# The second half of x on ScalarE's DMA queue, ahead of the constants, in an encoder layer on 8 cores

## The chip, the cores and the metric
The kernel runs as one program on the 8 cores of one Trainium2 chip, every core with its own 32 of the 256 tokens and with all weights. There is no exchange between cores. The metric is the device time in microseconds of the slowest core; lower is better.

## The reference
One encoder layer: a layer norm of the input, one mixer of 12 dilated and 4 differential attention heads, an output projection with residual and layer norm, then product-key experts (each token picks 16 of 16,384 experts in each of 8 heads), and a last layer norm.

```python
h = layer_norm(x, ln_emb_g, ln_emb_b)                     # x: 256 x 2048 f32
mix = hybrid_mixer(h, w_in, ..., w_out)                   # q, k, v of 16 heads, attention, @ w_out
h = layer_norm(ALPHA * h + mix, ln1_g, ln1_b)
q = h @ w_query                                           # scores against sub_keys, two top-16, one top-16
u = expert_u[idx]; a = g * gelu(einsum(u, h))             # 128 rows of u and of v for each token
y = einsum(a, expert_v[idx])
out = layer_norm(ALPHA * h + y, ln2_g, ln2_b)
```

## The kernel before, in words
Each core holds x in `h`, 128 partitions by 2 blocks of 2048 float32 (1 MiB a block, rows of 8 KB). Its block 0 holds the core's own tokens first. All weights are streamed in tiles of 1 MiB through `ring`, 16 slots deep, by SyncE (SP) alone. Tile by tile the order is `w_k_rot` and `w_q` in turn (the first 8 tiles, "FRONT"), then `w_k` and `w_q`, 16 tiles of `w_v`, 16 of `w_out`, and 16 of `w_query`. From tile 16 on SP waits, before each load, until TensorE has used the tile that stood in that slot (`wait_used`, the counters `k_used` and `w_used`). Behind the weights GpSimd gathers 32 rows of `peer_u` and 32 of `peer_v` per partition with indirect transfers, 1 MiB each.

The start is written out by hand, engine by engine:
- SP issues block 0 of x, block 1 of x (line 485, semaphores `x_in[0]` and `x_in[1]`), and then the weight tiles (line 351 is the load helper).
- ScalarE (ACT) issues three small transfers: `cst` (constants with rotary tables and the gains and biases of the first norm, 128 rows of 784 bytes), `own_mask` (32 rows of 1 KB) and `head_row` (one row of 2 KB), lines 539 to 541. Its first computation is four ACTIVATE on block 0 (line 546).
- VectorE (DVE) takes the statistics of block 0 (line 720, wait for `x_in[0]`), GpSimd (POOL) raises the variance to -1/2 (line 507), DVE makes `emb_shift`, then does the same for block 1 and normalises block 1 itself (line 731).
- TensorE (PE) has its own order in one queue: the product that spreads `own_mask` (line 1080, which waits for `mask_in` and for `x_in[1]`), the product that spreads `head_row` (line 1083, waits for `head_row_in`), one warming product (line 1086), and then `turn_h(0)`, the first transposes of the normalised tokens (line 1096). After that come the products with the first weight tiles (lines 1108 and 1118), and everything else up to the end of the attention and `w_out`.

Two names of the middle matter below. The products with `w_v` are line 1311; each frees one slot, and SP fills it with a tile of `w_out`. The products with `w_out` are line 1065, and free slots for `w_query`; those with `w_query` are line 1388.

Of the kernel before, what the change touches and what calls it, by code (L numbers as in the profile page):

```python
# [33 lines left out]
P = 128  # L34
D = 2048
S = 256
OWN = S // CORES
T = S // P
# [126 lines left out]
def encoder_layer(nc, x, constants, log_counts, w_k_rot, w_k, w_q, w_v, w_out, w_query, head_rows, ln_gains,  # L165
# [5 lines left out]
    def take(name, shape, dt=F32):  # L171
        size = 4 * int(np.prod(shape[1:]))
        t = nc.alloc_sbuf_tensor_at(name, shape, dt, offset=at[0])
        at[0] += size + -size % 32
        return t
# [31 lines left out]
    h = take("h", [P, T, D])  # L207
# [91 lines left out]
    x_in = [sem(f"x_in{t}") for t in range(T)]  # L299
# [41 lines left out]
    def load(eng, tile):  # L341
        if tile < FRONT:
            i, j = divmod(tile, 2)
            source = w_k_rot[i] if j == 0 else w_q[i]
        elif tile < V0:
            g, j = divmod(tile - Q0, GROUP)
            source = w_q[g * QUERY_TILES + j] if j < QUERY_TILES else w_k[g * KEY_TILES + j - QUERY_TILES]
        else:
            source = next(array[tile - first] for array, first in (
                (w_query, E0), (w_out, O0), (w_v, V0)) if tile >= first)  # L350
        return eng.dma_start(slot(tile)[:], source).then_inc(w_in[tile % SLOTS], 16)
# [8 lines left out]
    def wait_used(eng, tile):  # L360

        i, j = divmod(tile, 2)
        if tile < FRONT and j == 0:
            eng.wait_ge(k_used, (i + 1) * (KT // ROT_TILES))
        elif tile < FRONT:
            eng.wait_ge(w_used, i + 1)
        else:
            eng.wait_ge(w_used, tile - ROT_TILES + 1)
# [110 lines left out]
    with nc.Block() as block:  # L479

        @block.sync
        def _(sp):
            x_v = x.rearrange("(t p) d -> p t d", p=P)
            for t in range(T):
                sp.dma_start(h[:, t, :], x_v[:, t, :]).then_inc(x_in[t], 16)
            for tile in range(ALL_TILES):
                if tile >= SLOTS:
                    wait_used(sp, tile - SLOTS)
                load(sp, tile)
                if tile == O0 - 1 + SLOTS:  # L490

                    sp.dma_start(keysT[:], keys_t).then_inc(keys_in, 16)
            sp.wait_ge(final_done, 1)
            sp.dma_start(out[:, 0:HALF_W], final[:, 0:HALF_W]).then_inc(stored, 16)
            sp.wait_ge(stored, HALVES * 16)
# [40 lines left out]

        @block.scalar
        def _(act):
            act.dma_start(cst[:], constants).then_inc(const_in, 16)
            act.dma_start(own_mask[:], log_counts).then_inc(mask_in, 16)  # L540
            act.dma_start(head_row[:], head_rows).then_inc(head_row_in, 16)
# [961 lines left out]
```

## Time and profile before

| what | us |
|---|---|
| median of 3 runs | 475.05 (474.98 to 476.61) |
| profiled execution, its own time | 474.2 |
| span of its slowest core (core 0) | 472.4 |
| spans of the 8 cores | 469.8 to 472.4 |
| HBM traffic of core 0 | 154.31 MB read, 0.26 MB written |

The profiled execution took 1.8 us more than the span of its slowest core, and 0.85 us less than the median. Times within the profile are counted from the start of the core's span.

### The profile page before, as it was taken

Reading aid. Unit: us, or ns where it says so; the run is one execution under the profiler, and the core shown is the slowest. Engines: PE = TensorE matmul, PEld = TensorE weight load, DVE = VectorE, ACT = ScalarE, POOL = GpSimd, SP = SyncE. Lnnn points to the kernel's source line nnn. Section 1 sums busy time; section 2 is a strip of 40 time slices with the busy share of each in tenths; the row PEclk is TensorE's granted clock in tenths of the full one; section 3 lists DMA queues with packets and bytes.
Section 4 is the critical chain, followed back from the end, with each engine's and each line's share of the span. In section 5 each row is a group of like instructions: output and inputs, shape, how many; then the busy total and the mean of one; then the engine's idle time right before and its main releaser. Section 6 shows DMA issues by size and latency. Waiting matters only on the chain.

```text
span 472.4 us, 6579 instructions; the slowest of 8 cores (469.8 to 472.4 us)
## 1 busy us (share of the span) xinstructions
PE 302.3 (64%) x2910; PEld 148.7 (31%) x2910; DVE 151.5 (32%) x319; ACT 54.1 (11%) x130; POOL 90.8 (19%) x79
## 2 busy tenths in 40 slices
PE   0899999899999999899676411000422333346584
PEld 0454437374677555442323100000200111112232
DVE  2400162413321111200207009999633333320003
ACT  1412212112121211120001011000000000010000
POOL 0100000000000000000000742888883233300000
PEclk9999999999999999978666655555555555555568
DMA  7999999999999999999999999999999999999992
GB/s 226 334 338 341 346 343 339 334 312 341 339 341 343 341 341 319 342 342 341 340 350 336 327 308 348 343 346 340 340 349 314 337 348 333 335 345 344 333 321 86
DMA packets 21855, 155.01 MB, mean 328 GB/s; under 512 B 2449, under 2 KB 2865, under 8 KB 3138
## 3 DMA queue, kind: packets, MB, share of 16 engines
q1 hardware_dynamic: 12096, 87.17, 54.5%
q0 software_dynamic: 9360, 67.11, 41.8%
q8 instruction: 23, 0.38, 0.3%
q10 hardware_dynamic: 370, 0.30, 0.3%
q14 instruction: 6, 0.05, 0.0%
HBM read 154.31 MB, written 0.26 MB: 327 GB/s over the span
## 4 chain that ended last, share of the span: by engine, by line
PE 42%; DMA 16%; another core or an unknown queue 12%; POOL 9%; DVE 4%; issue 3%; ACT 2%; DVEq 0%; ACTq 0%
DMA rows<-peer_v,pick_row 10%; POOL rows L532 9%; PE bank L1422 8%; PE bank L1219 7%; PE bank L1285 6%; DMA ring<-w_query 5%; PE bank L1186 5%; PE bank L1311 3%; PE bank L1118 3%; PE bank L1071 2%; PE bank L1065 2%; PE bank L1435 1%; PE bank L1350 1%; PE bank L1374 1%
## 5 line engine op out<-in xcount | busy, mean ns | idle before, releaser
L1422 PE MATMUL bank<-rows,spread_coef 128*32 128x256 f32 x512 | 57.1, 595 | 107.7 <-DMA rows<-peer_v,pick_row 69.1
L1043 DVE CUSTOM_DVE_ANT_0 rows<-rows,x_rep 128x2048 f32<-128x2048 f32 x32 | 72.0, 2285 | 49.2 <-DMA rows<-peer_u,pick_row 47.5
L1422 PEld LDWEIGHTS bank<-rows,spread_coef 128*32 128x32 f32 x512 | 18.6, 151 | 145.4 <-DMA rows<-peer_v,pick_row 90.7
L532 POOL DMA_INDIRECT rows<-peer_v,pick_row x31 | 43.9, 1415 | 40.5 <-DVE pre L1043 20.1
L532 POOL DMA_INDIRECT rows<-peer_u,pick_row x32 | 41.0, 1282 | 55.0 <-DVE pick_row L1018 45.0
L512 POOL TENSOR_TENSOR rms<-rms,mhalf 128x4 f32<-128x4 f32 x1 | 1.0, 1015 | 181.8 <-DVE rms L919 181.8
L1388 PE MATMUL bank<-ring,h1T 128*32 128x256 f32 x256 | 23.7, 534 | 12.6 <-DMA ring<-w_query 5.4
L1108 PE MATMUL bank<-ring,hT 128*128 128x512 f32 x64 | 31.4, 636 | 0.3 <-ACT hT L555 0.3
L1285 PE MATMUL bank<-probsT,h 128*128 128x512 f32 (+2 forms) x76 | 31.6, 545 | 0.0
L1219 PE MATMUL bank<-hT,qwT_even 128*128 128x256 f32 x96 | 25.9, 393 | 0.0
L1186 PE MATMUL bank<-ring,qT_rest 32*32 32x512 f32 x416 | 22.1, 600 | 1.2 <-ACT qT_rest L583 0.7
L1118 PE MATMUL bank<-ring,hT 128*32 128x128 f32 x512 | 18.1, 276 | 1.4 <-ACT qT_rot L588 1.4
L1219 PEld LDWEIGHTS bank<-hT,qwT_even 128*128 128x128 f32 x96 | 16.5, 190 | 7.1 <-issue 4.1
L1219 PE MATMUL bank<-hT,qwT_odd 128*128 128x256 f32 x64 | 18.2, 397 | 0.0
L1311 PE MATMUL bank<-ring,zT 128*32 128x128 f32 x512 | 17.3, 276 | 0.9 <-ACT zT L555 0.8
L1388 PEld LDWEIGHTS bank<-ring,h1T 128*32 128x32 f32 x256 | 9.8, 145 | 25.5 <-issue 13.9
L914 DVE TENSOR_SCALAR zT<-bank,cst 128x384 f32<-128x384 f32 x8 | 5.4, 678 | 36.7 <-PE bank L1285 36.7
L1108 PEld LDWEIGHTS bank<-ring,hT 128*128 128x128 f32 x64 | 12.2, 201 | 14.7 <-issue 14.0
L946 DVE BATCH_NORM_STATS2 last_stats<-bank 128x6 f32<-128x256 f32 x2 | 0.9, 432 | 49.2 <-PE bank L1422 49.2
L1311 PEld LDWEIGHTS bank<-ring,zT 128*32 128x32 f32 x512 | 13.1, 109 | 11.3 <-issue 11.2
L1065 PE MATMUL bank<-ring,mixT 128*32 128x512 f32 x128 | 16.1, 668 | 0.0
L1285 PEld LDWEIGHTS bank<-probsT,h 128*128 128x128 f32 x76 | 12.6, 189 | 10.4 <-issue 9.0
(196 smaller groups left out, 269.4 us busy)
## 6 DMA issues: line engine op xcount, KB each, us to landing
ring<-w_q SPq DMA_DIRECT2D x16, 1024.0 KB, 30.4
ring<-w_v SPq DMA_DIRECT2D x16, 1024.0 KB, 29.2
ring<-w_out SPq DMA_DIRECT2D x16, 1024.0 KB, 14.3
ring<-w_query SPq DMA_DIRECT2D x16, 1024.0 KB, 25.0
ring<-w_k SPq DMA_DIRECT2D x12, 1024.0 KB, 32.3
ring<-w_k_rot SPq DMA_DIRECT2D x4, 1024.0 KB, 21.0
h<-x SPq DMA_DIRECT2D x2, 1024.0 KB, 9.5
keysT<-keys_t SPq DMA_DIRECT2D x1, 1024.0 KB, 17.2
```

The source lines that it names most:

```text
L532: nc.gpsimd.indirect_dma_start(rows[g % ROW_SLOTS][:], None, peer_u if of_u else peer_v, bass.IndirectOffsetOnAxis(pick_row[:, k:k + 1], 0 ...
L1043: nc.vector.tensor_tensor_reduce(u_rows[:], u_rows[:], x_rep[:], 1.0, 0.0, ALU.mult, ALU.add, pre[:, k:k + 1]).then_inc(dotted, 1)
L1065: ins = nc.tensor.matmul(out_bank[n * OWN:(n + 1) * OWN, :], stationary, tile[:, n * W:(n + 1) * W], start=start, stop=stop)
L1071: ins = nc.tensor.transpose(out_bank[:, i * P:(i + 1) * P], src[:, i * P:(i + 1) * P], ident)
L1108: ins = nc.tensor.matmul(bank[b][:], hT[:, kt, t * P:(t + 1) * P], rot_weights(kt), start=(kt == 0), stop=(kt == KT - 1))
L1118: ins = nc.tensor.matmul(query_bank(g)[n * OWN:(n + 1) * OWN, 0:DH], hT[:, kt, 0:OWN], slot(query_tile(g, kt))[:, c:c + DH], start=(kt == ...
L1186: ins = nc.tensor.matmul(bank[QW_BANKS[c]][n * OWN:(n + 1) * OWN, :], qT_rest[rows_r, b, n * OWN:(n + 1) * OWN], slot(key_tile(b, tile_of( ...
L1219: nc.tensor.matmul(score_bank(b), qwT(b)[:, kt, :], hT[:, kt, :], start=(kt == 0), stop=False)
L1285: ins = nc.tensor.matmul(z_bank(d)[:, columns], h[:, k, d * P:(d + 1) * P], probsT[:, k, columns], start=(k == 0), stop=(k == T - 1))
L1311: ins = nc.tensor.matmul(bank[b][n * OWN:(n + 1) * OWN, 0:DH], zT[:, kt, i * P + n * OWN:i * P + (n + 1) * OWN], slot(V0 + kt)[:, c:c + DH ...
L1388: ins = nc.tensor.matmul(bank[QUERY_BANK[u]][n * OWN:(n + 1) * OWN, 0:2 * P], h1T[:, i, n_of * OWN:(n_of + 1) * OWN], slot(tile)[:, c:c + ...
L1422: ins = nc.tensor.matmul(bank[V_BANKS[i]][n * OWN:(n + 1) * OWN, 0:HALF_W], spread_coef[:, k, :], rows[v_at(k) % ROW_SLOTS][:, c:c + HALF_ ...
```

## The change
SP issues only block 0 of x. ACT issues block 1 as its first transfer, on its own queue, and then `cst`, `own_mask` and `head_row` as before. The destinations, the semaphores and the waits are the same.

```diff
         @block.sync
         def _(sp):
-            x_v = x.rearrange("(t p) d -> p t d", p=P)
-            for t in range(T):
-                sp.dma_start(h[:, t, :], x_v[:, t, :]).then_inc(x_in[t], 16)
+            sp.dma_start(h[:, 0, :], x[0:P, :]).then_inc(x_in[0], 16)
             for tile in range(ALL_TILES):
...
         @block.scalar
         def _(act):
+            act.dma_start(h[:, 1, :], x[P:S, :]).then_inc(x_in[1], 16)
             act.dma_start(cst[:], constants).then_inc(const_in, 16)
             act.dma_start(own_mask[:], log_counts).then_inc(mask_in, 16)
             act.dma_start(head_row[:], head_rows).then_inc(head_row_in, 16)
```

The start of SP's queue before the change (`ring_80` is slot 0 of the ring):

```order
1 L485 DMA h<-x 128x2048 x2
2 L351 DMA ring_80<-w_k_rot 128x2048
3 L351 DMA ring_81<-w_q 128x2048
4 L351 DMA ring_82<-w_k_rot 128x2048
5 L351 DMA ring_83<-w_q 128x2048
```

The start of SP's queue now:

```order
0 L481 UNCONDITIONAL_BRANCH
1 L483 DMA h<-x 128x2048
2 L351 DMA ring_80<-w_k_rot 128x2048
3 L351 DMA ring_81<-w_q 128x2048
4 L351 DMA ring_82<-w_k_rot 128x2048
```

One of the two transfers of x is gone, and the first weight tile stands directly behind the other.

The start of ACT's queue before:

```order
0 L537 UNCONDITIONAL_BRANCH
1 L539 DMA cst<-constants 128x196
2 L540 DMA own_mask<-log_counts 32x256
3 L541 DMA head_row<-head_rows 1x512
4 L546 ACT_TABLE_LOAD
5 L546 ACTIVATE h<-h,emb_shift,rstd 128x512 x4
```

The start of ACT's queue now:

```order
0 L535 UNCONDITIONAL_BRANCH
1 L537 DMA h<-x 128x2048
2 L538 DMA cst<-constants 128x196
3 L539 DMA own_mask<-log_counts 32x256
4 L540 DMA head_row<-head_rows 1x512
5 L545 ACT_TABLE_LOAD
```

The three small transfers stand behind the 1 MiB of x. Nothing else moves on any engine.

## Rows read from the trace of the kernel before

**Rows 1.** Cores: span and mean granted TensorE clock.

```profile
core 0: 472.4 us, clock 0.756
core 1: 472.1 us, clock 0.757
...
core 7: 470.9 us, clock 0.755
```

**Rows 2.** The page's span in 40 slices: TensorE and DMA busy tenths.

```profile
PE   0899999899999999899676411000422333346584
...
DMA  7999999999999999999999999999999999999992
```

**Rows 3.** Windows, core 0: busy per engine, clock, DMA share, GB/s last.

```profile
2.00:8.00 6.00, 0.00 (x0) 0.00 (x0) 0.08 (x1) 1.28 (x1) 0.00 (x0) 1.00 0.93 238
...
16.00:100.00 84.00, 79.90 (x779) 42.23 (x778) 22.66 (x69) 18.46 (x45) 0.56 (x3) 1.00 1.00 339
100.00:200.00 100.00, 95.98 (x1123) 57.88 (x1115) 23.23 (x68) 19.40 (x53) 1.01 (x1) 1.00 1.00 337
```

**Rows 4.** TensorE's waits, core 0, 17 to 241 us: total, times, longest.

```profile
PE bank L1071 <- DVE h L938: 2.0, 1, 2.0
PE bank L1139 <- DVE q_rest L777: 1.8, 3, 1.1
PE bank L1118 <- ACT qT_rot L588: 1.4, 2, 0.7
PE bank L1388 <- DMA ring<-w_query: 1.2, 1, 1.2
```

**Rows 5.** The chain that ended last, core 0, 205 to 277 us.

```profile
208.46 7.67 PE bank L1065 x64
...
216.14 25.83 DMA ring<-w_query
```

**Rows 6.** DMA issues by line, core 0: KB each, median us to landing.

```profile
wide_out<-final SPq DMA_DIRECT2D x1, 128.0 KB, 1.8
...
cst<-constants ACTq DMA_DIRECT2D x1, 98.0 KB, 8.1
...
own_mask<-log_counts ACTq DMA_DIRECT2D x1, 32.0 KB, 9.6
```

**Rows 7.** SP's two transfers of x, core 0: issue times, us to landing.

```profile
L485 SPq DMA_DIRECT2D h<-x x2: 381/402/422, 0.7 to 1.2; - x2
...
DMA to landing us min/median/max: 7.9/9.5/11.1
```

**Rows 8.** The same two transfers on core 7: us to landing.

```profile
DMA to landing us min/median/max: 6.9/8.3/9.7
```

**Rows 9.** Timeline, core 0, 0 to 30 us: start, us, engine, line, [idle before].

```profile
8.66 2.47 DVE L720 BATCH_NORM_STATS2 emb_stats<-h 128x6 f32<-128x512 f32 x4 [6.58 <-DMA h<-x]
...
12.46 2.47 DVE L720 BATCH_NORM_STATS2 emb_stats<-h 128x6 f32<-128x512 f32 x4
...
13.45 1.91 PE L1083 MATMUL bank<-head_row,one_row 1*128 1x512 f32 x2
...
16.85 1.94 PE L1096 MATMUL bank<-made,h 128*128 128x128 f32 x8 [0.77 <-DVE h L731]
```

**Rows 10.** Timeline, core 7, 5 to 20 us.

```profile
7.70 2.47 DVE L720 BATCH_NORM_STATS2 emb_stats<-h 128x6 f32<-128x512 f32 x4 [5.62 <-DMA h<-x]
...
15.89 1.94 PE L1096 MATMUL bank<-made,h 128*128 128x128 f32 x8 [1.22 <-DVE h L731]
```

**Rows 11.** SP's waits, core 0, 100 to 200 us.

```profile
SPq L351 <- PE bank L1311: 56.0, 15, 21.2
```

**Rows 12.** First w_out tile, core 0: issue time, us to landing.

```profile
L351 SPq DMA_DIRECT2D ring<-w_out x1: 328/328/328, 156.7 to 156.7; - x1
...
DMA to landing us min/median/max: 10.8/10.8/10.8
```

**Rows 13.** First w_out tile, core 1.

```profile
DMA to landing us min/median/max: 9.2/9.2/9.2
```

**Rows 14.** First w_out tile, core 7.

```profile
L351 SPq DMA_DIRECT2D ring<-w_out x1: 328/328/328, 156.1 to 156.1; - x1
...
DMA to landing us min/median/max: 7.4/7.4/7.4
```

## The prediction, made before the changed kernel ran
> **What bounds the kernel now.** I looked first at the spans of the cores: 472.4 us for the slowest, core 0, and close to it for the others, core 7 being 1.5 us shorter [rows 1]. The profiled execution took 474.2 us, 1.8 us more than that span, and the median of the runs shown is 0.85 us above it. Then the slices of the span: from the second slice on the DMA row shows 9 to the end, while TensorE's row falls off after the middle [rows 2]. The windows say the same more closely: from 16 to 200 us the DMA share is 1.00 at 339 and 337 GB/s, and TensorE is busy for 79.90 of 84 us and 95.98 of 100 us [rows 3]. So two things run nearly full side by side up to 200 us, and one must ask which waits for which. TensorE's waits between 17 and 241 us hold no wait for a weight tile but one of 1.2 us on `w_query`; the others are for DVE and ACT and a few us in all [rows 4]. Until 216 us TensorE runs at its own pace, behind a DMA stream that is well ahead of it. At 216 us the chain of the end turns to 25.83 us of DMA that carries `w_query` [rows 5]. From there the stream decides, and it is the same stream from 2 us to the end: what sets the time is whether DMA is ever left without work. One MiB takes 3.1 us at 339 GB/s.
>
> What can leave it without work is SP's wait for free slots. SP is held back by the products with `w_v` for 56.0 us in all, 21.2 us at the longest [rows 11]. That longest wait ends at 156.7 us with the issue of the first `w_out` tile, which lands 10.8 us later [rows 12]; on core 1 the same tile lands after 9.2 us [rows 13], on core 7 it is issued at 156.1 and lands after 7.4 us [rows 14]. That is the thinnest stock that I found in the stream. A TensorE that is later by d issues this tile later by d, and DMA falls idle once d is larger than the stock.
>
> **How large the stock is.** Taken off the time to landing must be what a tile needs on a queue with nothing in it. No row shows that. From above: the first half of x lands 6.9 us after its issue on core 7, with constants beside it [rows 8]. From below: 128 KB of output land in 1.8 us [rows 6], and the other 7/8 MiB at 3.1 us a MiB add 2.7, so 4.5. I take 5.6, nearer the middle, since x shares its time with the constants and 128 KB go the other way. The stock is then 10.8 - 5.6 = 5.2 us on core 0 (3.9 to 6.3), 3.6 us on core 1 (2.3 to 4.7) and 1.8 us on core 7 (0.5 to 2.9).
>
> **The change, part by part.**
>
> Issue time. SP saves one issue of about 0.4 us, and ACT spends one [rows 7]. SP's next issues come 0.4 us earlier, and are worth nothing, since the transfers wait behind x in a stream that is already full. The issue on ACT delays its constants by 0.4 us, which the wait for x covers.
>
> Block 0 of x. Before, both blocks stand on one queue, one behind the other: issued at 0.75 and 1.2, they land at 8.65 and 12.3 us on core 0 [rows 7]. Now they stand on two queues. Do two queues take turns row by row? `cst` has as many rows as block 0, was issued at the same time, and landed after 8.1 us beside x's 7.9, though it has a tenth of the bytes; and `own_mask`, issued beside block 1 with 32 KB, landed after 9.6 against 11.1 us [rows 6, 7]. So a queue with short rows is held to the pace of the long rows beside it, about one for one. With rows of 8 KB on both, the two blocks then end together, at the time at which the second ended before, less the 132 KB of constants that no longer run ahead of it (0.4 us): 12.3 - 0.4 = 11.9 us for both. Block 1 gains 0.4 us, block 0 loses 11.9 - 8.65 = 3.25 us. The Trainium skill, page "DMA: Bandwidth & Descriptors", section "Issuing engines are not separate DMA queues", says that transfers started by different engines run on the same 16 DMA engines and interleave, so that a second issuer saves only issue time. By that rule the gain would be the 0.4 us of the issue and no more, and the two blocks would share one rate; the landings of `cst` and x agree with it.
>
> DVE. It takes block 0 first, and block 1 in 3.80 us behind it (8.66 to 12.46) [rows 9]. Block 1 no longer has to be waited for, but the chain from block 0 is that long by itself, because the row of 12.46 starts the moment both are there. So the statistics of both, the normalised tokens, and with them `turn_h(0)`, are later by 3.25 us on core 0, and on core 7 by 10.9 - 0.4 - 7.7 = 2.8 us [rows 8, 10].
>
> The constants. They now follow 1 MiB on ACT's queue, with weight tiles of SP beside them. `cst` takes the turns of one weight tile, 3.1 us and 0.3 us of its own; `own_mask` landed 1.95 us behind `cst` before (1.2 + 9.6 against 0.75 + 8.1) [rows 6]; for `head_row`, whose landing no row shows, I take 1.2 us more (between 0.4 for one row beside another and 1.95, what the 32 rows took). That makes 11.9 + 3.4 + 1.95 + 1.2 = 18.4 us for `head_row` on core 0. TensorE's queue is held by it: the product of line 1083 began at 13.45, and its work and the warming product up to the transposes took 2.63 us (16.85 - 0.77 - 13.45) [rows 9]. `turn_h(0)` can start at 18.4 + 2.63 = 21.0 us instead of 16.85: 4.2 us later. This is more than DVE's 3.25, so the constants set the start. Behind this wait stand all of TensorE's products, and behind ACT's copies of the mask its hT copies; both wait for TensorE anyway. On core 7 the same steps give 10.5 + 3.4 + 1.95 + 1.2 + 2.63 = 19.7 instead of 15.89 [rows 10], 3.8 us later. The bounds are DVE's path from below, 2.8 us, and about 6 us from above, if the small rows go at half the pace that `cst` had beside x.
>
> Where the delay goes. TensorE has no slack up to 216 us [rows 3, 4], so 4 us go with it to 156 us, and from there to 216 us, where 25.83 us of waiting swallow them [rows 5]. SP's slots come free 4 us later. Against the stocks: core 0, 4.2 against 5.2, nothing. Core 1, for which I take the 3.8 of core 7, against 3.6, 0.2 us: 472.3. Core 7, 3.8 against 1.8, 2.0 us of an idle DMA: 470.9 + 2.0 = 472.9. The slowest core becomes core 7 at 472.9 us, 0.5 us more than now. Sum: issue 0, block 1 0, block 0 and constants hidden behind the stock but for 0.5. That is 474.7 for the profiled execution and 475.5 us on the scale of the median. By the bounds: the least delay against the largest stock gives 475.0; the largest likely one of core 7, 4.2 against 0.5 us, gives 474.6 for its span, 477.2 for the median. About half a per cent, 2.4 us, is what a measurement of this kernel can tell from no change.
>
> **The rivals.**
>
> The constants starve (slower). If `head_row` lands so late that TensorE loses over 1.8 + 1.5 + 2.4 = 5.7 us on core 7, the end is later by more than half a per cent. It would come if each short row waits for two long ones: cst's turns cost 6.2 instead of 3.1 us, and those of the other two about twice theirs, 6 us more in all, a delay of about 9.8 us on core 7, 8.0 us of it past the stock: 478.9 for the span, 481.6 us for the median. Against it: `cst` held pace with x. For it: DMA runs only 238 GB/s from 2 to 8 us [rows 3], so the start has costs that bytes don't explain. Chance 0.12.
>
> Blocks of rows instead of turns (slower). If an engine emptied its whole share of one transfer before it turned to the other queue, x would land as before, but each constant behind one full weight tile: `head_row` near 12.3 + 3 x 3.1 + 0.7 = 22.3, a delay of 8.1 us on core 0, 2.9 us past its stock, and some 6.3 us past that of core 7: 477.2 for the span, 479.9 us for the median. Against it: `own_mask` landed 1.5 us ahead of block 1 [rows 6, 7]. The same page, section "Queues, rings and completion order", says that an engine drains a whole packet of about 9 to 17 descriptors from one ring before it switches; if a row were one descriptor, that would be this case, and the landing of `own_mask` speaks against it. Chance 0.05.
>
> A fuller start (faster). From 2 to 8 us DMA moves 238 instead of 339 GB/s, which is worth 1.8 us. If two queues with long rows fill it, all that follows in the stream comes earlier by up to 1.8 us: 473.3 us for the median. The DMA share there is already 0.93 [rows 3], and the small rows are only put off, so I give it 0.10, with 0.03 past half a per cent.
>
> No effect at all. The delay stays under every stock: 475.05 us. Chance 0.15.
>
> **How the numbers follow.** The likeliest case, a delay that leaks a little on the thinnest core, has 0.58 and gives 475.5 us, its own range 474.6 to 477.2. With the faster rival at 473.3 below and a part of the slower ones above I let the range go from 473.6 to 478.2. Slower by over 0.5%: 0.12 + 0.05 and 0.02 of the likeliest case, 0.19. Faster: 0.03. The rest, 0.78, is the same.
>
> **What the changed profile would show.** The landings of the two blocks at the same time near 12 us; DVE's first statistics 3 us later; the product of `head_row` near 18.4 and the first transposes near 21 us on core 0; line 351's first `w_out` tile issued near 161 us, its time to landing shorter by what it is later, except on core 7; the wait at 216 us shorter by 4 us. Wrong would be: first transposes no later than before, or a span over 474.5 us with windows of low DMA share between 160 and 170 us.

## The result: slower by 0.77%, and where it was lost
The changed kernel took 479.29 us (median of 6 runs, 477.9 to 481.12) against 475.36 us for the kernel before (6 runs on the same chip, 474.98 to 476.61): ratio 1.0077, 95% interval 1.0053 to 1.0102. The profiled execution took 477.9 us. This is outside the predicted range, on its slow side. In some executions the cores of one die run longer at a lower granted clock; such executions are left out of all medians and ratios here.

The spans of the cores spread further apart than before [rows 1], though one core, core 6, is even shorter:

```profile
core 0: 475.4 us, clock 0.764
core 1: 472.8 us, clock 0.760
core 2: 476.1 us, clock 0.774
...
core 5: 475.7 us, clock 0.771
core 6: 470.5 us, clock 0.774
```

The start comes first. This is the timeline of core 0, to be laid beside [rows 9]:

```profile
11.09 2.47 DVE L719 BATCH_NORM_STATS2 emb_stats<-h 128x6 f32<-128x512 f32 x4 [9.01 <-DMA h<-x]
...
14.89 2.46 DVE L719 BATCH_NORM_STATS2 emb_stats<-h 128x6 f32<-128x512 f32 x4
...
17.84 1.19 PE L1079 MATMUL bank<-own_mask,made 32*128 32x256 f32 x2 [17.84 <-DMA own_mask<-log_counts]
...
18.83 1.91 PE L1082 MATMUL bank<-head_row,one_row 1*128 1x512 f32 x2
...
21.26 1.91 PE L1095 MATMUL bank<-made,h 128*128 128x128 f32 x8
```

Block 0 of x is seen at 11.09 instead of 8.66 us. TensorE now waits for `own_mask`, where it waited for x before, and its first transposes have no wait of their own left: they stand right behind `head_row` and the warming product, at 21.26 instead of 16.85 us.

The page of the slowest core, core 2, shows what this does 140 us later. These are its DMA row and the GB/s of the 40 slices, against [rows 2]:

```profile
DMA  8999999999999599999999999999999999999993
GB/s 217 336 343 341 346 335 340 326 319 341 341 346 344 169 315 330 340 342 337 332 344 348 328 341 332 350 343 341 343 335 332 335 341 334 345 346 343 328 333 139
```

The slice from 155 to 167 us has fallen to 5 tenths and 169 GB/s. No other slice has changed like it. The windows of core 2 show the hole closely (the DMA share stands before the last number, the granted clock before the share):

```profile
156.00:158.00 2.00, 2.00 (x9) 1.53 (x8) 0.43 (x2) 0.10 (x1) 0.00 (x0) 0.88 1.02 356
158.00:160.00 2.00, 1.55 (x7) 0.73 (x6) 0.81 (x3) 0.76 (x3) 0.00 (x0) 1.00 0.63 259
160.00:162.00 2.00, 2.00 (x8) 1.15 (x7) 0.00 (x0) 0.00 (x0) 0.00 (x0) 1.00 0.25 101
162.00:164.00 2.00, 1.25 (x17) 1.08 (x19) 0.91 (x2) 1.02 (x2) 0.00 (x0) 1.00 0.01 4
164.00:166.00 2.00, 2.00 (x56) 1.68 (x52) 0.09 (x1) 0.43 (x1) 0.00 (x0) 1.00 0.23 25
166.00:168.00 2.00, 2.00 (x24) 0.95 (x16) 0.00 (x0) 0.59 (x2) 0.00 (x0) 1.00 0.78 205
```

And the first `w_out` tile of that core, its issue and the time to its landing, against [rows 12]:

```profile
L351 SPq DMA_DIRECT2D ring<-w_out x1: 328/328/328, 164.9 to 164.9; - x1
...
DMA to landing us min/median/max: 6.1/6.1/6.1
```

The share goes down in steps, 0.63, 0.25, 0.01: the 16 DMA engines don't run dry together but one after the other, over some 4 us. The counts of the tile's semaphore, one for each of the 16 engines, say the same: they reported the last `w_v` tile of core 2 one by one between 158.9 and 162.9 us. From the packets of the same trace I summed the idle time of DMA between 150 and 175 us: 6.1 us on core 2, 3.0 us as the mean of the 8 cores, against 0.05 before. The span of core 2 is 3.8 us longer than before, the slowest core's is 3.7 us longer (476.1 against 472.4), and so is the profiled execution (477.9 against 474.2). So the hole is large enough for the whole change, and larger: in the mean of the 8 cores the spans grew by 1.9 us (471.7 to 473.6), and about 1 us of the 3.0 is won back after 262 us, where DMA is idle for 9.8 us instead of 10.8.

### The profile page after: what moved, and what is told of

Same layout as the page of the kernel before. It is cut to its first block, busy times and chain, and to the rows that moved or that the text cites. A ratio compares the mean times of both kernels' runs of the same rounds, so it can differ in the third digit from the quotient of the medians.

```text
span 476.1 us, 6579 instructions; the slowest of 8 cores (470.5 to 476.1 us)
## 1 busy us (share of the span) xinstructions
PE 298.9 (63%) x2910; PEld 147.9 (31%) x2910; DVE 151.7 (32%) x319; ACT 54.2 (11%) x130; POOL 88.0 (18%) x79
## 4 chain that ended last, share of the span: by engine, by line
PE 42%; DMA 19%; another core or an unknown queue 8%; POOL 8%; DVE 4%; issue 2%; ACT 1%; DVEq 0%; ACTq 0%
DMA rows<-peer_v,pick_row 10%; DMA ring<-w_query 9%; PE bank L1421 8%; POOL rows L530 8%; PE bank L1218 7%; PE bank L1284 6%; PE bank L1185 5%; PE bank L1064 3%; PE bank L1310 3%; PE bank L1117 3%; PE bank L1070 2%; PE bank L1434 1%; PE bank L1349 1%; PE bank L1329 1%
## 5 line engine op out<-in xcount | busy, mean ns | idle before, releaser
L1421 PEld LDWEIGHTS bank<-rows,spread_coef 128*32 128x32 f32 x512 | 18.4, 151 | 150.2 <-DMA rows<-peer_v,pick_row 96.4
L530 POOL DMA_INDIRECT rows<-peer_v,pick_row x31 | 40.5, 1308 | 43.5 <-DVE pre L1042 24.9
L1107 PE MATMUL bank<-ring,hT 128*128 128x512 f32 x64 | 33.4, 670 | 0.3 <-ACT hT L554 0.3
L1387 PE MATMUL bank<-ring,h1T 128*32 128x256 f32 x256 | 19.9, 459 | 19.2 <-DMA ring<-w_query 15.8
L1387 PEld LDWEIGHTS bank<-ring,h1T 128*32 128x32 f32 x256 | 8.7, 129 | 29.7 <-DMA ring<-w_query 19.7
L1310 PEld LDWEIGHTS bank<-ring,zT 128*32 128x32 f32 x512 | 13.1, 110 | 11.3 <-issue 11.2
## 6 DMA issues: line engine op xcount, KB each, us to landing
ring<-w_out SPq DMA_DIRECT2D x16, 1024.0 KB, 10.3
```

What stands on the lines that cost most here:

```text
L530: nc.gpsimd.indirect_dma_start(rows[g % ROW_SLOTS][:], None, peer_u if of_u else peer_v, bass.IndirectOffsetOnAxis(pick_row[:, k:k + 1], 0 ...
L1107: ins = nc.tensor.matmul(bank[b][:], hT[:, kt, t * P:(t + 1) * P], rot_weights(kt), start=(kt == 0), stop=(kt == KT - 1))
L1310: ins = nc.tensor.matmul(bank[b][n * OWN:(n + 1) * OWN, 0:DH], zT[:, kt, i * P + n * OWN:i * P + (n + 1) * OWN], slot(V0 + kt)[:, c:c + DH ...
L1387: ins = nc.tensor.matmul(bank[QUERY_BANK[u]][n * OWN:(n + 1) * OWN, 0:2 * P], h1T[:, i, n_of * OWN:(n_of + 1) * OWN], slot(tile)[:, c:c + ...
L1421: ins = nc.tensor.matmul(bank[V_BANKS[i]][n * OWN:(n + 1) * OWN, 0:HALF_W], spread_coef[:, k, :], rows[v_at(k) % ROW_SLOTS][:, c:c + HALF_ ...
```

## The experiments
The runs fell on three chips, whose numbers are on record. On number 3 (the three doses, constants on SP) the kernel before took 481.0 us, on number 11 (constants late, changed kernel the second time, the two other orders) 481.1 us, on number 1 (the last three runs) 475.0 us. The first measurement, with 475.4 us, names no chip. Ratios are always against the kernel before on the same chip. In what follows, lateness means how much later TensorE starts; idle DMA is the mean over 8 cores, summed from the packets between 150 and 175 us of the profiled execution.

**Lateness alone, three doses.** Transfers as before; DVE takes the statistics of block 0 once, twice or three times more (`K`):

```diff
                 dve.wait_ge(x_in[t], 16)
+                for again in range(K if t == 0 else 0):
+                    for q in range(4):
+                        n = step_of(nc.vector.bn_stats(emb_stats[:, 0, q, :], h[:, 0, q * 512:(q + 1) * 512]))
+                    dve.wait_ge(chain.sem, n)
```

> The kernel before with both blocks of x on SP, so that no transfer is moved. DVE takes the statistics of block 0 twice instead of once (4 more of L720, 2.47 us and a short wait), which makes TensorE's first transposes about 2.5 us later and changes nothing else. Theory 1 (TensorE's lateness alone costs the time, once it is larger than the stock of work that the fastest DMA engines have at the first w_out tile, about 2.5 us: before, the first w_out packet starts 3.5 us after its issue, 1.0 of it needed even with nothing queued): just at the edge, 475.4 to 476.2 us, ratio 1.000 to 1.002. Theory 2 (the two queues side by side cost DMA rate, lateness is hidden): ratio 1.000. Theory 3 (lateness costs one for one, no stock): 477.9 us, ratio 1.005.

> The same with the statistics of block 0 taken three times: the first transposes about 5 us later, as in the changed kernel (4.4 to 5.8 us), with all transfers as before. Theory 1: 2.5 us past the stock, 477.5 to 478.5 us, ratio 1.004 to 1.007, with DMA idle for 2 to 4 us between 150 and 175 us. Theory 2: within 0.2% of the kernel before, no idle DMA. Theory 3: 480.4 us, ratio 1.010.

> The same with the statistics of block 0 taken four times: the first transposes about 7.6 us later. Theory 1: 5 us past the stock, 480 to 481.5 us, ratio 1.010 to 1.013: the step from two to three repeats costs its full 2.6 us, that from none to one nearly nothing. Theory 2: at most the stock by the time to landing (5.9 us) exceeded by 1.7, so 477.1 us, ratio 1.004. Theory 3: 482.9 us, ratio 1.016.

Measured: ratios 0.9997 (0.9981 to 1.0013), 1.0027 (1.0007 to 1.0046) and 1.0074 (1.0049 to 1.0099). The first transposes stood at 19.0, 21.8 and 24.0 us in the mean of the cores, against 16.4 in the profile of the kernel before, taken on another chip. With no transfer moved at all, TensorE's lateness makes the loss, and not in proportion: the first dose cost nothing, the second 1.4 us more, the third another 2.3 us (0.0047 of 481). The hole is at the same place. This is the slowest core of the third dose, core 6:

```profile
156.00:160.00 4.00, 3.78 (x16) 2.61 (x14) 0.77 (x4) 0.60 (x2) 0.00 (x0) 1.00 0.99 334
160.00:164.00 4.00, 3.76 (x18) 2.66 (x18) 0.47 (x2) 0.53 (x2) 0.00 (x0) 1.00 0.41 166
164.00:168.00 4.00, 3.24 (x71) 2.47 (x70) 1.00 (x2) 1.79 (x4) 0.00 (x0) 1.00 0.05 16
```

The absolute times expected were those of a 475 us chip; the ratios of the second and third dose were expected at 1.004 to 1.007 and 1.010 to 1.013, and came out 0.1% and 0.3% below the lower ends. Theory 1 had the right form and too small a stock for this chip. Theory 2 (lateness is hidden) is out by the third dose, whose interval begins at 1.0049 against its 1.004, and by the idle DMA of the second (1.7 us, where it expected none). Theory 3 (one for one) is out by all three.

**The three parts of the late start.** First the constants moved to SP, behind block 0, so that only the sharing of x is left:

```diff
             sp.dma_start(h[:, 0, :], x[0:P, :]).then_inc(x_in[0], 16)
+            sp.dma_start(cst[:], constants).then_inc(const_in, 16)
+            sp.dma_start(own_mask[:], log_counts).then_inc(mask_in, 16)
+            sp.dma_start(head_row[:], head_rows).then_inc(head_row_in, 16)
```

(and the same three lines taken from ACT).

> The changed kernel with the three transfers of constants moved from ACT's queue to SP's, directly behind block 0 of x; block 1 stays alone on ACT's queue. The two halves of x still share the DMA engines, but the constants no longer wait behind block 1 in turns with weight tiles. Theory 1a (of the delay of 4.4 us on core 0, DVE's wait for block 0 makes 2.5 to 3, the constants the rest): own_mask lands near 13 us instead of 17.6, the first transposes stand at about 19.5 instead of 21.3 us on core 0, and the time falls to 476 to 477.5 us, ratio 1.001 to 1.004. If the constants were no part of it: no change against the changed kernel, 479.3 us. If they were all of it: 475.4 us.

Then both blocks of x on SP as before, with the constants alone late:

```diff
+            act.wait_ge(x_in[0], 16)
             act.dma_start(cst[:], constants).then_inc(const_in, 16)
```

> The kernel before with both blocks of x on SP, and ACT issuing its three transfers of constants only when block 0 of x has landed (one wait added ahead of them). So block 0 is not late and DVE not either, and the constants alone come late, beside weight tiles: own_mask near 17 us. Theory 1: the first transposes stand behind head_row, 3 to 5 us late, and the time is that of the changed kernel, ratio 1.002 to 1.008. If block 0 alone were the cause of the loss: ratio 1.000.

And the changed kernel again beside them:

> The changed kernel itself, beside the others on one chip, since its first measurement was made on another chip than the runs with repeated statistics. Theory 1 (TensorE's lateness is the whole cause): the first transposes are 4 to 6 us later than in the kernel before, so it lies between the runs with 5 and 7.6 us of lateness, ratio 1.003 to 1.008. Theory 2 (the two queues cost something of their own): clearly above the run with 7.6 us of lateness (ratio 1.0074), over 1.009. If the dips of TensorE's granted clock to 0.81 near 35 and 59 us belong to the change, they show again; if they were chance, the ratio is nearer to 1.003.

Measured, constants on SP (chip 3): 1.0006 (0.9989 to 1.0023). Measured on chip 11: constants late 1.0028 (1.0013 to 1.0042); changed kernel 1.0014 (1.0000 to 1.0028), under the 1.003 to 1.008 that theory 1 expected of it, which is a miss. With the constants on SP the first transposes wait for DVE, as the bracket shows, and stand at 19.44 us on core 0:

```profile
11.99 1.19 PE L1079 MATMUL bank<-own_mask,made 32*128 32x256 f32 x2 [11.99 <-DMA own_mask<-log_counts]
...
19.44 1.94 PE L1095 MATMUL bank<-made,h 128*128 128x128 f32 x8 [3.83 <-DVE h L730]
```

With the constants late they stand at 21.72 us there:

```profile
18.31 1.19 PE L1081 MATMUL bank<-own_mask,made 32*128 32x256 f32 x2 [18.31 <-DMA own_mask<-log_counts]
...
21.72 1.91 PE L1097 MATMUL bank<-made,h 128*128 128x128 f32 x8
```

So the sharing of x alone makes TensorE about 3.1 us late (first transposes at 19.5 us as the mean of 8 cores, 16.4 in the profile of before), and the constants alone make it 6 us late here, since they are issued even later than in the changed kernel; in the changed kernel (20.9 us) the constants cover the lateness of x. Either delays TensorE; on chips of 481 us the lateness of x alone stays nearly within the stock, and that of the constants does not. The intervals of the changed kernel and of the constants on SP overlap, and the two fell on different chips, so the runs don't separate these two times; the idle DMA of one profiled execution each, 0.3 us with the constants on SP against 0.7 us, points the way expected and is no proof.

**The order on TensorE.** The changed kernel with the products on the constants put behind the first transposes:

```diff
-            pe.wait_ge(mask_in, 16)
-            nc.tensor.matmul(bank[CONST_BANKS[0]][:, 0:S], same[0:OWN, :], own_mask[:], ...)
-            pe.wait_ge(head_row_in, 16)
-            nc.tensor.matmul(bank[CONST_BANKS[1]][:], one_row[:], head_row[:], ...)
             nc.tensor.matmul(bank[WARM_BANK][:, 0:P], same, ident, start=True, stop=True)
...
             turn_h(0)
+            (the four lines above)
```

(With them ACT's three copies of these products move behind its first two copies of `hT`, and TensorE's wait for `x_in[1]` ahead of them is dropped.)

> The changed kernel with the two products on own_mask and head_row moved on TensorE from ahead of the first transposes to behind the first four of them, and ACT's three copies of them behind its first two copies of hT; the transfers are those of the changed kernel. Theory 1: the first transposes wait for DVE alone and stand near 19.7 us instead of 21.3 on core 0, but the first product with a weight tile still needs the copies of head_row, near 22.5 instead of 23.5. The w_out issue comes about 1 us earlier than in the changed kernel, and a ratio 0.001 to 0.003 below it. If lateness at the start did not matter: no change against it.

Measured 1.0018 (0.9999 to 1.0036), no better than the changed kernel, and the expectation on the weight tiles missed. The first four transposes did come at 19.66 us, but the two products now stand between them and the next ones instead of in a wait:

```profile
19.66 1.09 PE L1088 MATMUL bank<-made,h 128*128 128x128 f32 x4 [16.67 <-DVE h L731]
20.68 1.22 PE L1117 MATMUL bank<-own_mask,made 32*128 32x256 f32 x2
...
21.70 1.91 PE L1120 MATMUL bank<-head_row,one_row 1*128 1x512 f32 x2
23.54 1.12 PE L1088 MATMUL bank<-made,h 128*128 128x128 f32 x4
...
24.66 3.75 PE L1100 MATMUL bank<-ring,hT 128*128 128x512 f32 x4
```

The first product with a weight tile stands at 24.66 us on the core shown, and at 24.2 in the mean of the cores against 23.1 for the changed kernel on this chip; the first `w_out` issue came at 162.3 us in the mean, against 160.5.

**The constants first, block 1 last on ACT's queue:**

```diff
-            act.dma_start(h[:, 1, :], x[P:S, :]).then_inc(x_in[1], 16)
             act.dma_start(cst[:], constants).then_inc(const_in, 16)
             act.dma_start(own_mask[:], log_counts).then_inc(mask_in, 16)
             act.dma_start(head_row[:], head_rows).then_inc(head_row_in, 16)
+            act.dma_start(h[:, 1, :], x[P:S, :]).then_inc(x_in[1], 16)
```

> The changed kernel with the order on ACT's queue turned round: the three transfers of constants first, then block 1 of x. Block 0 then stands beside the constants as in the kernel before (lands near 8.7 us), and block 1 shares with the first weight tile, so that it lands near 15 instead of 12.3 us. Theory 1: DVE's second statistics, and the first transposes, are later by 2.5 to 3.5 us than before, ratio 1.000 to 1.003, below the changed kernel. If the two queues cost something by themselves it would be as slow as the changed kernel.

Measured 1.0015 (1.0000 to 1.0030): within the ratio expected, but not below the changed kernel. Block 0 did land early (DVE sees it at 8.4 us in the mean), but block 1 gave way to the weight tiles that share the DMA engines with it, and the first transposes came at 21.5 us, 5 us late instead of 2.5 to 3.5. Whichever transfer stands second beside SP's stream pays.

**Late in the middle, and caught up in the middle.** First the start of the kernel before, and 12 products that nobody reads just ahead of line 1285:

```diff
+            for _ in range(12):
+                nc.tensor.matmul(bank[4][:], ident, h[:, 0, 0:W], start=True, stop=True)
             weigh_tokens(0, FIRST)
```

> The kernel before, its start untouched, with 12 products of 128x512 (about 0.43 us each, 5.1 us) that nobody reads put on TensorE near 150 us, between the attention scores and the products of line 1285. So TensorE is late only there, just ahead of the products with w_v that free the slots for w_out. Theory 1 (the only way by which lateness costs is the issue of the first w_out tiles): the same as 5 us of lateness at the start, ratio 1.002 to 1.006, the first w_out issue near 162 us, DMA idle for 1 to 3 us between 150 and 175 us. Rival (a late start costs at the start itself, in the DMA stream of the first 20 us): ratio 1.000.

Then the third dose of lateness, with 20 of the 160 products of the scores left out, so that part of their sums is missing from the output:

```diff
+                    if b not in (2, 3) or kt < 6:
                         nc.tensor.matmul(score_bank(b), qwT(b)[:, kt, :], hT[:, kt, :], start=(kt == 0), stop=False)
```

> The run with the statistics of block 0 taken four times (7.6 us late at the start, ratio 1.0074), with 20 of the 160 products of the attention scores left out (of two of the five groups, from the seventh on, 20 x 0.39 = 7.8 us of TensorE's work between 90 and 140 us), so that part of the scores' sums is missing from the output. Theory 1: TensorE has caught up when the first w_out slot comes free (issue near 157 us), DMA is idle for less than 0.3 us between 150 and 175 us, and the loss is gone: ratio 0.999 to 1.001. Rival (the late start costs by itself): ratio stays near 1.007.

And the changed kernel a third time beside them:

> The changed kernel once more, with more rounds. Its first measurement gave a ratio of 1.0077 where the kernel before took 475.4 us, the second 1.0014 where it took 481.1 us. Theory 1: the slower the chip's DMA stream, the more of it is left at 156 us and the larger the stock, so on a chip with 481 us again 1.001 to 1.003, on one with 475 us again 1.006 to 1.010. Rival (the first ratio was chance of the granted clock): about 1.001 to 1.003 on either.

This was a 475 us chip. The products in the middle cost twice what I had taken (24 halves in 10.46 us), so that TensorE was 10 us late there. Only two of its four executions are left for a comparison; they took 482.39 and 484.04 us against 474.98, too few for an interval; 8.7 us of DMA were idle and the first `w_out` issue stood at 166.4 us in the mean. A start that is not late at all thus loses the same way when TensorE is late at 156 us:

```profile
149.84 10.46 PE L1293 MATMUL bank<-h,made 128*128 128x512 f32 x24
```

The late start with the shorter middle: ratio 1.0000 (0.9987 to 1.0013). 7.6 us of lateness at the start (first transposes at 23.8 us) cost nothing once TensorE has caught up by 156 us. The hole is gone on core 7, the slowest:

```profile
156.00:160.00 4.00, 4.00 (x60) 2.25 (x56) 0.07 (x1) 1.02 (x2) 0.00 (x0) 1.00 0.98 318
160.00:164.00 4.00, 4.00 (x69) 2.37 (x62) 0.93 (x2) 1.02 (x2) 0.00 (x0) 1.00 0.96 342
164.00:168.00 4.00, 4.00 (x39) 1.92 (x39) 0.99 (x2) 0.00 (x0) 0.00 (x0) 1.00 1.01 354
```

The third run of the changed kernel: 1.0053 (1.0037 to 1.0068), slightly under the 1.006 to 1.010 expected, and above the 1.001 to 1.003 of the rival that put the first ratio down to chance. Its slowest core, core 6, shows the hole again:

```profile
156.00:160.00 4.00, 3.54 (x15) 2.10 (x14) 0.81 (x3) 0.47 (x3) 0.00 (x0) 1.00 0.87 306
160.00:164.00 4.00, 3.24 (x75) 2.74 (x74) 0.99 (x2) 1.75 (x4) 0.00 (x0) 1.00 0.15 61
164.00:168.00 4.00, 4.00 (x50) 1.98 (x39) 1.00 (x2) 0.29 (x1) 0.00 (x0) 1.00 0.81 270
```

Ordered by the one thing that theory 1 names, the issue of the first `w_out` tile, the idle DMA of all profiles falls in line; the ratios do too but for one (1.0018), within their intervals. Issue and idle time are means over the 8 cores of one profiled execution; the kernel before was profiled in the first measurement only:

| chip | kernel | first w_out issue, us | idle DMA, us | ratio |
|---|---|---|---|---|
| 475 us, not named | before | 156.0 | 0.05 | 1 |
| 475 us, no. 1 | 7.6 us late, caught up | 156.9 | 0.3 | 1.0000 |
| 475 us, no. 1 | changed, third | 160.2 | 2.3 | 1.0053 |
| 475 us, not named | changed, first | 161.0 | 3.0 | 1.0077 |
| 475 us, no. 1 | late in the middle | 166.4 | 8.7 | |
| 481 us, no. 3 | 2.5 us late | 158.3 | 0.1 | 0.9997 |
| 481 us, no. 3 | constants on SP | 159.1 | 0.3 | 1.0006 |
| 481 us, no. 11 | changed, second | 160.5 | 0.7 | 1.0014 |
| 481 us, no. 11 | block 1 last | 161.4 | 1.1 | 1.0015 |
| 481 us, no. 3 | 5 us late | 161.9 | 1.7 | 1.0027 |
| 481 us, no. 11 | constants late | 161.9 | 1.8 | 1.0028 |
| 481 us, no. 11 | constants behind transposes | 162.3 | 2.2 | 1.0018 |
| 481 us, no. 3 | 7.6 us late | 163.8 | 3.7 | 1.0074 |

For the same lateness a slower chip has less idle DMA: at 160.2 and 160.5 us the idle time is 2.3 and 0.7. Its stream needs longer for the same bytes, and so has more left when TensorE frees the slot: from 16 to 80 us the changed kernel moved 341 GB/s on chip 1 and 335 GB/s on chip 11 (means of 8 cores). The packets ahead of the first `w_out` tile had all been started, by their count, at 158.8 to 160.2 us in the kernel before on a 475 us chip, and at 161.4 to 162.7 with the first dose of lateness and next to no idle DMA on a 481 us chip. That the rate is the reason fits these figures; no run varied it alone.

## Why the prediction was wrong
**The start** was right on core 0. Both blocks of x landed together (at 11.05 and 11.3 us on core 0, predicted 11.9), `own_mask` at 17.6 (17.25), the product of `head_row` at 18.83 (18.4), the first transposes at 21.26 (21.0, so 4.4 us late against 4.2). The constants and not block 0 set the start, as forecast. On core 7 the delay was mis-sized: 3.8 us were forecast, and the transposes came 5.8 us later, near the upper bound that the prediction gave (about 6), to be laid beside [rows 10]:

```profile
21.66 1.92 PE L1095 MATMUL bank<-made,h 128*128 128x128 f32 x8
```

That two queues take turns row by row held: the halves of x landed 10.3 and 10.5 us after their issue on two queues. The Trainium skill, page "DMA: Bandwidth & Descriptors", section "Rules for kernel authors", advises against two transfers for two halves because both use the same 16 engines; here the halves are of tokens and not of partitions, and these landings agree with it.

**The issue, block 1 and the fuller start** were right or rightly given little: from 2 to 8 us core 0 moved 255 GB/s, against 238 before [rows 3], which is worth 0.3 us.

**The step that failed is the size of the stock.** The prediction said that core 0 has 5.2 us in hand at 156.7 us, so that 4.2 us of lateness cost nothing there. It took the time from issue to landing of the first `w_out` tile and subtracted 5.6 us, what a tile needs on an empty queue. The 5.6 was right as a mean. When TensorE was late in the middle, the queue had run dry on all 8 cores, and the tile landed 4.8 to 6.6 us after its issue, 5.6 in the mean; these are cores 0 and 1 of that run:

```profile
DMA to landing us min/median/max: 4.8/4.8/4.8
...
DMA to landing us min/median/max: 6.6/6.6/6.6
```

What was wrong is to read the stock from a landing at all. A tile has landed when the last of the 16 engines has delivered its share, and the others run out before that one. On core 0 of the kernel before they reported the last `w_v` tile between 158.6 and 164.7 us, the first of them only 1.9 us after the issue at 156.7. The count of packets gives the mean of the engines: at 160.2 us, 3.5 us after the issue, they had together started as many 8 KB packets as all tiles ahead of the first `w_out` tile hold. From issue to first packet 1.0 us passes on a queue with nothing in it (164.94 to 165.92 on core 2 after the change; 0.9 to 2.4 us on the 8 cores of the run late in the middle). With 1.0 that leaves 2.5 us as a mean of the engines and not 5.2, and under 1 us for the engine that is furthest ahead; over the 8 cores the mean was 1.7 to 3.3 us. The packets stood in the trace of the kernel before, and the prediction used landings alone. (The expectation of the first dose has the first `w_out` packet start 3.5 us after its issue; that is the place by count, and the engines ahead had started theirs before.)

The profile of the changed kernel agrees with this stock. On core 0 the first `w_out` issue was 5.9 us later than before, 3.4 us past the 2.5, and DMA was idle for 3.3 us; on core 2 it was 8.1 us later, 5.8 us past its 2.3, and 6.1 us were idle. Cores 4 and 6 were late by less than their stock and still lost 1.4 and 0.7 us, as the engines ahead run out first.

With 2.5 us the sum of the prediction would have been 4.2 - 2.5 = 1.7 us for core 0, and 3.8 - 1.7 = 2.1 us for core 7. That is 474.1 us for the slowest span and 476.8 us for the median. With the 5.8 us that core 7 was in fact late at the start, its span becomes 470.9 + 5.8 - 1.7 = 475.0 us and the median 477.7: near the third measurement (2.4 us more than before), and still under the first (3.9 us more).

**Which core ends last** was wrong as well. I gave the loss to core 7 alone. By the count of packets it did have the least in hand (1.7 us), and its span grew by 3.4 us, from 470.9 to 474.3; but cores 0, 2 and 5 had 2.3 to 2.7 us in hand where I had taken 5.2 for core 0, and became the slowest. The time is that of whichever comes latest.

**The lateness grew on the way**, in the first measurement, where the prediction had carried its 4 us unchanged from the start to 156 us. On core 2 the first transposes were 4.6 us late and the first `w_out` issue 8.1 us. On cores 0 to 3 TensorE was granted 0.81 of its clock for 11 to 13 us before 65 us, each time after a stretch in which it was busy without a gap, and on cores 2 and 3 for 4.5 us more from 153 us on, just ahead of the first `w_out` issue. The 11.4 and 4.5 us of core 2 at 0.81 are worth about 3.0 us of work, an estimate, of the 3.5 that its lateness grew. These are two stretches of core 2:

```profile
30.00:45.00 15.00, 15.00 (x84) 7.44 (x85) 0.00 (x0) 3.06 (x6) 0.00 (x0) 0.91 1.00 344
58.00:65.00 7.00, 6.43 (x30) 2.54 (x28) 1.47 (x6) 1.32 (x6) 0.00 (x0) 0.90 0.99 335
```

In the profile of before the clock stands at 1.00 there on all 8 cores (core 0 in [rows 3]), and in none of the ten others in which TensorE starts late, the two of the changed kernel among them, did the clock fall before 125 us. In the third measurement the lateness did pass unchanged, 4.0 us at the first transposes and 4.1 at the first `w_out` issue in the mean of the cores. So the dips are no fixed part of the change, and with them the ratio was 1.0077, without them 1.0053 on a chip of the same speed. Whether the dips account for this difference is open: the intervals overlap, and only the profiled execution of the first measurement shows its clock by stretches. Cores 4 to 7, without the dips, were 2.0 to 5.5 us late at the first `w_out` issue and still had 0.7 to 3.4 us of idle DMA.

**The rivals.** Starving constants needed 5.7 us of lateness on core 7 to cost half a per cent; its first transposes were 5.8 us late, so that threshold was just reached there, but not the 9.8 us that this rival forecast, and on the other cores the lateness was 2.4 to 5.6 us. It was the threshold that lay too high. Blocks of rows instead of turns are excluded by the landings of x. The likeliest case had the right mechanism, a leak at the first `w_out` tiles, but forecast it at 0.5 us where 3.9 and 2.4 us were measured.

No experiment points to a version that beats the kernel before: with the stream never dry, all come out at its time.

## What to carry to other kernels
When DMA sets the end, an engine far from the end can still be on the path: ask at which slot the stream waits for it with the least left to do, and read that stock from the packets still queued at that moment, not from the landing of the transfer that depends on the wait: a landing is that of the slowest DMA engine. Whatever makes the consumer start later is paid for there, 100 us and more downstream, beyond the stock. A large transfer put on a second queue in front of small ones that a start waits for delays the small ones by its own length and by their turns beside the first queue.

## What the runs showed of the hardware that was not expected
The 16 DMA engines of a core drift apart in a long stream: the DMA share of core 2 fell over about 4 us, between 158 and 162 us, and on core 0 of the kernel before the engines finished their shares of one tile over 6.2 us (158.6 to 164.7). On a queue that had run dry, 0.9 to 2.4 us passed from issue to first packet, on different cores of one execution. Chips differed by 1.3% in the time of the same program (475.0 and 481.0 us), and the same change cost 0.53% on a faster one and 0.14% on a slower one, with intervals that don't overlap.
